# RWKV-7 chunk recurrence: the incoming state enters through a precomputed product W instead of through MV

**Trace summary.** One profiled execution on the slowest core, in us unless ns is written; L12 is line 12 of the kernel. 1 busy time (PEld: TensorE's weight loads), 2 busy tenths in 40 slices (PEclk: granted clock), 3 DMA queues, 4 the chain that ended last, 5 costly groups with the idle time before them and its releaser, 6 DMA issues.

```text
span 1696.7 us, 23172 instructions
## 1 busy us (share of the span) xinstructions
PE 1610.0 (95%) x7860; PEld 1169.1 (69%) x7860; DVE 1337.0 (79%) x1172; ACT 1026.4 (60%) x886; POOL 595.8 (35%) x369
## 2 busy tenths in 40 slices
PE   6999969999997999999999999999999999999993
PEld 5687757788655767777777777777777777777772
DVE  4589654444267889999899999999998989989893
ACT  4434224422145777777777777777777777777772
POOL 5633312131323121433434334343333443334420
PEclk9999959999998999999999999999999999999997
DMA  5232000201158999999999999999999999999994
GB/s 185 87 97 74 14 13 1 100 1 51 34 199 284 336 393 372 378 379 379 370 374 376 382 374 380 369 383 378 377 377 365 380 385 377 378 365 382 379 352 131
DMA packets 146141, 467.07 MB, mean 275 GB/s; under 512 B 20870, under 2 KB 34348, under 8 KB 146028
## 3 DMA queue, kind: packets, MB, share of 16 engines
q1 hardware_dynamic: 136284, 437.36, 68.5%
q0 software_dynamic: 9664, 28.53, 7.2%
q10 hardware_dynamic: 144, 0.52, 0.1%
HBM read 443.67 MB, written 22.71 MB: 275 GB/s over the span
## 4 chain that ended last, share of the span: by engine, by line
PE 82%; DVE 10%; DMA 3%; issue 2%; ACT 2%; SPq 0%; another core or an unknown queue 0%; POOL 0%; DVEq 0%; POOLq 0%; ACTq 0%
PE banks L1606 21%; PE banks L1608 20%; PE banks L1607 20%; PE banks L1615 2%; PE banks L1551 2%; PE banks L1447 1%; PE banks L1457 1%; PE banks L1601 1%; PE banks L1635 1%; PE banks L1279 1%; PE banks L1343 1%; PE banks L1280 1%; PE banks L1281 1%; DMA x_sum<-xs 1%; DMA slots<-in_expert_w_dram 1%
## 5 line engine op out<-in xcount | busy, mean ns | idle before, releaser
L1931 DVE TENSOR_TENSOR lo<-slots,hi 128x2048 fp32r<-128x2048 f32 x384 | 862.9, 2287 | 55.0 <-PE banks L1608 48.2
L1074 ACT CAST hi<-slots 128x2048 fp32r<-128x2048 f32 x384 | 734.1, 1912 | 244.9 <-DMA slots<-in_expert_w_dram 133.0
L1606 PE MATMUL banks<-lo,x_hi 128*96 128x512 f32 x1024 | 408.1, 399 | 0.0
L1608 PE MATMUL banks<-hi,x_lo 128*96 128x512 f32 x1024 | 403.3, 394 | 0.0
L1607 PE MATMUL banks<-hi,x_hi 128*96 128x512 f32 x1024 | 402.4, 393 | 0.0
L877 POOL DMA_INDIRECT x_sum<-hT,idy x32 | 93.0, 2907 | 462.8 <-ACT hT L1157 448.9
L902 POOL COPY idx_all<-ovf_pair 96x2 int32 x28 | 160.9, 5746 | 159.0 <-DMA ovf_pair<-slot_tokens,ovf_col 159.0
L1608 PEld LDWEIGHTS banks<-hi,x_lo 128*96 128x96 f32 x1024 | 165.8, 162 | 72.4
L1607 PEld LDWEIGHTS banks<-hi,x_hi 128*96 128x96 f32 x1024 | 166.3, 162 | 67.4
L1606 PEld LDWEIGHTS banks<-lo,x_hi 128*96 128x96 f32 x1024 | 165.8, 162 | 66.7
L1606 PE MATMUL banks<-lo,a_hi 128*96 128x512 f32 x512 | 202.2, 395 | 6.0 <-DVE a_lo L2112 4.1
(11 more groups left out here) (372 smaller groups left out, 1957.6 us busy)
## 6 DMA issues: line engine op xcount, KB each, us to landing
slots<-in_expert_w_dram SPq DMA_DIRECT2D x384, 1024.0 KB, 11.7
slots<-in_w_in_dram SPq DMA_DIRECT2D x13, 1024.0 KB, 5.2
xs<-in_x_dram SPq DMA_DIRECT2D x8, 512.0 KB, 6.1
slots<-in_w_out_dram SPq DMA_DIRECT2D x2, 2048.0 KB, 7.8
x_sum<-xs SPq DMA_DIRECT2D x4, 512.0 KB, 15.7
h_rows<-slots SPq DMA_DIRECT2D x4, 512.0 KB, 2.6
xs<-x_sum SPq DMA_DIRECT2D x4, 512.0 KB, 7.0
x_sum<-xs POOLq DMA_DIRECT2D x3, 512.0 KB, 10.3
```

Of the source, the lines that this page charges most:

```text
L1074: nc.scalar.copy(w_hi[n % HI][:, :, :], raw[r]).then_inc(hi_ready, 1)
L1606: nc.tensor.matmul(out, x_h, w_l, start=first, stop=False)
L1608: return nc.tensor.matmul(out, x_l, w_h, start=False, stop=last)
L1931: tensor_tensor(w_lo[n % LO][:, :, :], raw[n % RAW], w_hi[n % HI][:, :, :], ALU.subtract).then_inc(lo_ready, 1)
```

**Old kernel.**

| | before |
|---|---|
| median of 3 runs | 1698.49 us (1695.7 to 1704.9) |
| the profiled execution, its own time | 1698.49 us |
| span of its trace | 1696.7 us |
| mean granted TensorE clock | 0.971 |
| busy: TensorE matmul (PE), VectorE (DVE) | 1610.0 us (95%), 1337.0 us (79%) |
| busy: ScalarE (ACT), GpSimd (POOL) | 1026.4 us (60%), 595.8 us (35%) |
| chain that ended last, shares | PE 82%, DVE 10%, DMA 3%, issue 2%, ACT 2% |

**Task.**

```python
def step(S, inp):
    r_t, w_t, k_t, v_t, kk_t, a_t = inp
    s_kk = jnp.einsum('bhvk,bhk->bhv', S, kk_t)
    S = (S * w_t[:, :, None, :]
         - s_kk[..., None] * (kk_t * a_t)[:, :, None, :]
         + v_t[..., None] * k_t[:, :, None, :])
    return S, jnp.einsum('bhvk,bhk->bhv', S, r_t)

S0 = jnp.zeros((B, H, N, N), jnp.float32)
_, y = lax.scan(step, S0, seq_inputs)
```

**Change tried.** Two stages are added for each chunk, and the incoming state moves from `MV` to `U`. `at` transposes A into token order (four transposes, and a ScalarE copy into `Atok`). `W` multiplies, for each head, the token-ordered A by `XT` (eight matmuls with a stationary operand of 128x64 and 128 moving columns, the heads' results in alternate halves of the partitions, and a ScalarE copy into `WT`). `MV` now holds only the scores times V. `U` sums `XT` times MV over eight matmuls and `WT` times the incoming state over four, in one PSUM bank. `MV` and `W` stand at the end of `prepare`, ahead of `U`; the wait for the state moves from `MV` to `U`.

```diff
+        Atok = per_chunk(region(qkf, 3 * H * C, HW), region(Lf, H * C, HW))
...
+        WT = per_chunk(*(region(m, o, JT * C).rearrange("p (j t) -> p j t", j=JT)
+                         for m, o in ((sbf, HW), (XTf, H * C + HW))))
...
         def prepare(tt):
-            return [("vt", tt), ("bt", tt), ("kt", tt)] \
-                + [("KAR", tt, g, jj) for jj in range(2) for g in range(2)] + [("BR", tt, g) for g in range(2)]
+            return [("vt", tt), ("bt", tt), ("kt", tt), ("at", tt)] \
+                + [("KAR", tt, g, jj) for jj in range(2) for g in range(2)] + [("BR", tt, g) for g in range(2)] \
+                + [("MV", tt), ("W", tt)]
...
         rwkv_stages += between(inversion((2, 3)),
-                               prepare(0) + [("MV", 0), ("U", 0), ("Yfrom", 0), ("state", 0), ("Y", 0)]
-                               + prepare(1) + [("MV", 1), ("U", 1), ("yT", 0), ("Yfrom", 1), ("state", 1), ("Y", 1)]
-                               + prepare(2))
-        rwkv_stages += [("MV", 2)] + between(prepare(3), [("U", 2), ("Yfrom", 2), ("state", 2), ("yT", 1), ("Y", 2)])
-
-        rwkv_stages += [("MV", 3), ("U", 3), ("o", 0, 0), ("Yfrom", 3), ("o", 0, 1), ("yT", 2), ("Y", 3),
+                               prepare(0) + [("U", 0), ("Yfrom", 0), ("state", 0), ("Y", 0)]
+                               + prepare(1) + [("U", 1), ("yT", 0), ("Yfrom", 1), ("state", 1), ("Y", 1)]
+                               + prepare(2)[:-1])
+        rwkv_stages += [("W", 2)] + between(prepare(3), [("U", 2), ("Yfrom", 2), ("state", 2), ("yT", 1), ("Y", 2)])
+
+        rwkv_stages += [("U", 3), ("o", 0, 0), ("Yfrom", 3), ("o", 0, 1), ("yT", 2), ("Y", 3),
...
-            elif kind in ("vt", "bt", "kt", "KAR", "BR", "MV") and tt < 3:
+            elif kind in ("vt", "bt", "kt", "at", "KAR", "BR", "MV", "W") and tt < 3:
...
+                elif kind == "at":
+                    move(st, Atok[tt], ps)
+                elif kind == "W":
+                    move(st, WT[tt], ps.rearrange("p (j t) -> p j t", j=JT))
...
+                elif kind == "at":
+                    token_tile_T(st, lambda j: AR[:, j, tt, 0:C])
...
+                elif kind == "W":
+                    ps = begin(*st)
+                    emptied(pe, "at", tt)
+                    for hf in range(2):
+                        emptied(pe, "XT", tt, LEVELS - 1, hf)
+                    for h, j, lo in heads:
+                        ins = nc.tensor.matmul(ps[lo:lo + N, j * C:(j + 1) * C], Atok[tt][:, h * N:(h + 1) * N], XT[:, tt, h, :],
+                                               start=True, stop=True)
+                    end(ins, *st)
                 elif kind == "MV":
                     ps = begin(*st)
                     emptied(pe, "vt", tt)
                     pe.wait_ge(scores_masked, 6 * tt + 4)
                     for h in range(H):
-                        nc.tensor.matmul(ps[:, h * N:(h + 1) * N], KAR[tt][:, h, 0:C], V[q][:, h * N:(h + 1) * N],
-                                         start=(h == 0), stop=False, skip_group_check=True)
-                    pe.wait_ge(state_ready, tt + 1)
-                    for j in range(JT):
-                        ins = nc.tensor.matmul(ps[:, j * P:(j + 1) * P], AR[:, j, tt, 0:C], ST[:, j, :],
-                                               start=False, stop=True, skip_group_check=True)
+                        ins = nc.tensor.matmul(ps[:, h * N:(h + 1) * N], KAR[tt][:, h, 0:C], V[q][:, h * N:(h + 1) * N],
+                                               start=True, stop=True)
                     end(ins, *st)
                 elif kind == "U":
 
 
                     ps = begin(*st)
+                    emptied(pe, "W", tt)
                     emptied(pe, "MV", tt)
-                    for hf in range(2):
-                        emptied(pe, "XT", tt, LEVELS - 1, hf)
+                    pe.wait_ge(state_ready, tt + 1)
                     for h in range(H):
-                        ins = nc.tensor.matmul(ps[:, h * N:(h + 1) * N], XT[:, tt, h, :], MV[tt][:, h * N:(h + 1) * N],
-                                               start=True, stop=True)
+                        nc.tensor.matmul(ps[:, h * N:(h + 1) * N], XT[:, tt, h, :], MV[tt][:, h * N:(h + 1) * N],
+                                         start=(h == 0), stop=False, skip_group_check=True)
+                    for j in range(JT):
+                        ins = nc.tensor.matmul(ps[:, j * P:(j + 1) * P], WT[tt][:, j, :], ST[:, j, :],
+                                               start=False, stop=True, skip_group_check=True)
                     end(ins, *st)
```

**Effect.** The kernel now needs 0.62% more time.

| | before | after |
|---|---|---|
| median | 1697.62 us (20 runs, 1693.2 to 1708.4) | 1708.40 us (20 runs, 1703.01 to 1714.52) |
| ratio, 95% interval | | 1.0062 [1.0050, 1.0074] |
| span of the profiled execution | 1696.7 us | 1709.6 us |
| its granted clock of TensorE | 0.971 | 0.967 |
| TensorE matmul busy, instructions | 1610.0 us, 7860 | 1619.6 us, 7940 |

What follows compares the result with a forecast made beforehand. The prediction took TensorE to set the pace where the change acts; 1.6 us of added transposes and W per chunk, 6.3 for four, on 1698.5 gave about 1704.5 us, range 1699 to 1709.5.

Steps and rivals of the forecast that it cites:

- within half a per cent: Whole kernel: the time was to change by less than the half-per-cent bound, at about 1704.5 us; chance 0.70.
- 1698.5 + 6.3: Whole kernel: 1698.5 us before plus 6.3 us of added TensorE work in four chunks, given as about 1704.5 us.
- the 1709 us of a case: Four chunks' W without overlapping halves, 8.7 us, plus 1.5 us of PSUM bank waits: about 1709 us; slower had chance 0.22.
- TensorE bounds it: Around chunk 2's U, TensorE was said to set the pace: busy 11.71 of 12 us, VectorE 2.62, ScalarE 2.25.
- the old hop was covered: State product of MV, copy, U: only 0.29 us idle ahead of chunk 2's U and 0.72 ahead of chunk 3's.
- The price of the added work: Per chunk on TensorE: four transposes 0.44 us plus W 1.13 us, 1.6 us; 6.3 us for four chunks.
- The strongest counter-case: W's halves do not overlap: its 16 instructions cost 1.73 us, the four chunks 8.7 us; slower had chance 0.22.
- W, its copy and U stand in the same order as MV, its copy and U did: Ahead of U: same order and copy size as before, so the idle 0.29 and 0.72 us would not go away.
- some tenths: TensorE's 2.3 us wait for the copy of chunk 1's v stays, perhaps some tenths longer, with fewer inversion stages between.

**Why the prediction was right, and which step failed.**

**What was measured.** The change made the kernel slower by 0.62%, 1697.6 to 1708.4 us. The prediction was 1704.5 us with a range of 1699 to 1709.5: the range held the time, the direction of the sum was right, its size was 6 us where 10.8 came, and "within half a per cent", the likeliest case it named, did not happen. Its own terms, 1698.5 + 6.3, give 1704.8 and not 1704.5. That the time fell inside the range is in part luck: near its upper end stood the 1709 us of a case with a product W that takes 1.73 us and 1.5 us of waits for PSUM banks, and W took 1.02 us.

**The main cause.** TensorE sets the pace in the recurrence, and the change gives it more work and more waits there. Between the first transpose of the second inversion and the first output projection the profiled executions take 100.5 us before and 111.5 after. Of the 11.0 us, 3.9 are work at full clock, 3.6 are idle time of TensorE, and 3.5 are lost because the clock granted to TensorE fell to half behind waits. With the two new stages (transposes of A, product W) in place but the state product left in MV, the kernel took 1702.3 us, 1.0036 of before; with all the arithmetic of the change and only the order of stages altered so that TensorE does not wait at U, 1703.0 us, 1.0038. By these ratios about 6 us come with the added stages wherever U does not wait for them, and the other 4 to 5 us with the new hop from W through ScalarE to U and the clock behind it. The intervals of these two ratios, [1.0018, 1.0054] and [1.0023, 1.0054], just overlap that of the changed kernel, [1.0050, 1.0074]; their distances from it, taken from these intervals, are 0.0026 ± 0.0022 and 0.0024 ± 0.0020, so that each of these kernels is faster than the changed one, by an amount that the runs fix only roughly. Over 40 executions of the changed kernel and 18 of the one before, the span times its mean granted clock grew by 6.0 us and the rest of the span, lost to a lower clock, by 5.8.

**TensorE bounds it, and the old hop was covered: right.** The prediction said that taking the state product and a copy off the path from state to state would win nothing, since TensorE was idle only 0.29 and 0.72 us there. No gain showed: the same stages with the state product left on the old path were, if anything, faster.

**The price of the added work: right.** The prediction took 0.44 us for four transposes, and for W the 1.13 us of the product that updates the state, shaped like it, 6.3 us in all. W took 1.02 us, so the work is 5.8 us. With W computed twice over, in an order in which U did not wait, the work at full clock in this stretch grew by 3.9 us, where four times W is 4.1. The strongest counter-case, that W's halves would not overlap and it would take 1.73 us, did not come. The Trainium skill, "TensorEngine Tiling (Array Packing)", section "Key Properties", states that different tiles can execute weight loads and matmuls in parallel; the trace agrees, 16 instructions of W, with 128 moving columns, in 1.02 us, where 16 with a stationary operand 128 wide and 64 moving columns take 1.73.

**Not seen: neighbours that overlap.** The new stages pushed KAR and BR stages next to each other. Three KAR stages in a row take 1.92 us, one alone 1.06, and KAR and BR together fell from 22.5 to 20.7 us of the chain. That gave 1.8 us back, so the added work came out at 3.9 us.

**"W, its copy and U stand in the same order as MV, its copy and U did", so no wait changes: the step that failed.** This premise of the prediction looked at the idle time of two of the four chunks, and at TensorE's list alone. At chunks 0 and 1 an inversion stage of 0.89 us had stood between MV and U and hidden the copy; with six more stages against the same number of inversion stages none is left between W and U, and U waits 0.73 us at each. At chunk 3 W's copy stands, in ScalarE's own order, behind MV's copy and a square root that waits for VectorE; before, a BR stage more lay between Y and the copy of MV, and the square root was done when that copy was due. TensorE now waits 1.7 us there, where it waited 0.72. The waits at U grew from 1.0 to 3.2 us. The two waits for ScalarE behind Y of chunks 0 and 1 grew from 3.7 to 5.1, where the prediction had "some tenths" for the first and did not name the second. Together that is the 3.6 us.

**No term for the clock.** The prediction's sum has none. In the changed kernel the granted clock is 0.50 in the 4 us from 440 on, half of full speed, right behind the 1.7 us wait, and U and the first output projection take 3.2 us longer for it. In the kernel before it is 1.00 there. Over all executions the time lost to a lower clock is 46.9 us before and 52.7 after. The Trainium skill, "TensorE: Matmul & The Clock Gate", Part 1, states that a monitor of TensorE's activity switches its clock between full and half rate; the records agree, 1.00 and 0.50 here.

**What stays open.** How much of the loss to the clock is the one at U of chunk 3: moving Y so that this wait and the fall behind it vanish gave 1704.5 us, 1.0050 [1.0030, 1.0071], which is not apart from the changed kernel. And with all waits at U gone by the order of stages the time lost to the clock was still 49.8 us against 45.5 of before in the same comparison; no run shows what these 4.3 us hang on.

**What to carry to other kernels.**

Where every engine walks one list of stages, an added stage costs its own time and also moves every other stage against its neighbours: for each product that is copied and used at once, look at what stands between product and use on TensorE, and at what stands ahead of the copy in the copying engine's order, in every round of the loop and not only in the one whose row is shown. Shortening a dependency chain wins nothing where the engine already has other work in the gap. A cover moved from one hop is taken from another: putting the BR stages behind W closed the waits at U and opened one of 2.3 us at MV, and that kernel took 1.0098 of before; one BR stage ahead of W and MV and one behind them closed nearly all of both, at 1.0038.

**What the runs showed of the hardware that was not expected.**

Short waits of TensorE can cost more than their length, and not always. In the seven profiled executions TensorE waited 23 times for 1.4 us or more between 325 and 450 us; behind 12 of these waits the granted clock fell to half for some 3 to 7 us, and there was no fall without such a wait just ahead of it. The same wait of 2.8 us ahead of a transpose of chunk 1 was followed by a fall (0.83 and 0.75 in the next two stretches of 4 us) in the changed kernel, and by none in the kernel with the state product left in MV; the 1.7 us wait at U of chunk 3 was followed by one in the one trace that has it. Single times of one kernel scatter more in this part than in the rest: the changed kernel's runs lie between 1703 and 1715 us, and their full-clock part scatters by 1.7 us (standard deviation), the lost part by 3.2.

Matmul stages whose stationary operand covers half of the array overlap across stages, not only within one: two neighbouring KAR stages on opposite halves of the rows take 1.07 us together, one alone 1.06.
